# Two modulation slabs moved into former row buffers, root tables loaded by a constant's root, and a final scaling in two halves

**Trace summary.** How to read it: one execution, slowest core, us unless ns; L and a number is a source line. 1 busy time by engine, 2 the same in 40 slices (tenths; PEclk the granted TensorE clock), 3 DMA queues, 4 the chain that set the end, 5 groups by cost and what they waited for, 6 DMA issues and landing times.

```text
span 1740.2 us, 28793 instructions
## 1 busy us (share of the span) xinstructions
PE 1633.1 (94%) x11530; PEld 1463.8 (84%) x11530; DVE 1172.2 (67%) x1985; ACT 662.5 (38%) x1265; POOL 412.1 (24%) x327
## 2 busy tenths in 40 slices
PE   5999889996899899999999989989999999999997
PEld 3978679996898899998898547879988986989997
DVE  3565458985998596788888687655556447665554
ACT  3434323332433353333112137544334432354443
POOL 0563424442444543434443310000000000000000
PEclk7999999998999999999999999989999999999999
DMA  9568699999999999999999999865474430445442
GB/s 387 227 264 368 248 424 418 405 403 422 408 409 420 417 364 423 422 420 418 420 413 421 420 386 362 322 230 194 157 302 177 188 145 24 176 189 194 179 167 91
DMA packets 58162, 540.58 MB, mean 311 GB/s; under 512 B 6448, under 2 KB 6576, under 8 KB 7728
## 3 DMA queue, kind: packets, MB, share of 16 engines
q1 hardware_dynamic: 21024, 269.27, 39.2%
q0 software_dynamic: 37008, 269.50, 37.7%
HBM read 537.70 MB, written 1.05 MB: 310 GB/s over the span
## 4 chain that ended last, share of the span: by engine, by line
PE 54%; DMA 23%; DVE 13%; issue 7%; ACT 2%; POOL 1%; SPq 0%; POOLq 0%; DVEq 0%; ACTq 0%
PE psum L485 54%; DMA arena<-in_experts,idx_stage 17%; DVE arena L2335 4%; DMA ring<-in_w_ada 2%; DMA ring<-in_w_ffn 2%; DVE arena L2324 2%; DMA ring<-in_w_in 1%; POOL arena L1272 1%; DVE ring_r L1837 1%; DMA ring<-in_w_out 1%; ACT ring_r L1325 0%; DVE arena_r L1903 0%; DVE small L2324 0%; DVE arena L2443 0%; DVE x_t L2238 0%
## 5 line engine op out<-in xcount | busy, mean ns | idle before, releaser
L2324 DVE CUSTOM_DVE_ANT_0 arena<-arena 128x1024 f32<-128x1024 f32 x256 | 313.6, 1225 | 142.7 <-DMA arena<-in_experts,idx_stage 135.6
L1837 DVE TENSOR_TENSOR ring_r<-ring,ring_r 128x1024 fp32r<-128x1024 f32 (+1 forms) x216 | 258.6, 1214 | 213.5 <-ACT ring_r L1325 212.3
L1272 POOL DMA_INDIRECT arena<-in_experts,idx_stage x256 | 303.4, 1185 | 356.8 <-DVE arena L2335 152.1
L1325 ACT ACTIVATE ring_r<-ring 128x1024 fp32r<-128x1024 f32 (+1 forms) x216 | 222.8, 1047 | 194.6 <-PE psum L485 136.3
L485 PE MATMUL psum<-small_r,ring_r 128*128 128x256 f32 x1600 | 289.1, 284 | 5.9 <-DVE h_t_r L1925 4.1
L485 PE MATMUL psum<-small,arena 128*128 128x128 f32 x2080 | 252.4, 283 | 30.2 <-ACT small L1699 29.4
L485 PEld LDWEIGHTS psum<-small,arena 128*128 128x128 f32 x2080 | 247.6, 199 | 34.3 <-ACT small L1699 27.6
L485 PEld LDWEIGHTS psum<-small_r,ring_r 128*128 128x128 f32 x1600 | 246.8, 190 | 11.3 <-issue 10.8
L485 PE MATMUL psum<-h_t,ring 128*128 128x256 f32 (+1 forms) x1360 | 247.4, 340 | 2.1 <-ACT h_t L1581 2.1
L485 PEld LDWEIGHTS psum<-h_t,ring 128*128 128x128 f32 x1360 | 218.7, 191 | 24.8 <-issue 3.8
L485 PE MATMUL psum<-arena_r,ring_r 128*128 128x256 f32 x1552 | 227.2, 281 | 2.8 <-DVE arena_r L1903 2.8
(11 more groups left out here) (263 smaller groups left out, 1701.0 us busy)
## 6 DMA issues: line engine op xcount, KB each, us to landing
ring<-in_w_ffn SPq DMA_DIRECT2D x34, 2048.0 KB
ring<-in_w_in SPq DMA_DIRECT2D x31, 2048.0 KB, 11.1
ring<-in_w_ada SPq DMA_DIRECT2D x25, 2048.0 KB, 10.9
ring<-in_w_ffn SPq DMA_DIRECT2D x24, 1408.0 KB
arena<-in_w_ada SPq DMA_DIRECT2D x5, 2048.0 KB, 13.2
ring<-in_w_out SPq DMA_DIRECT2D x4, 2048.0 KB
ring<-in_peer_wq SPq DMA_DIRECT2D x4, 2048.0 KB, 18.2
ring<-in_p_ret SPq DMA_DIRECT2D x4, 2048.0 KB
```

Of the source, the lines that this page charges most:

```text
L1272: nc.gpsimd.indirect_dma_start(rows[slot % GBUF], None, dram["experts"], bass.IndirectOffsetOnAxis(ap=idx_stage[:, slot:slot + 1], axis=0) ...
L1325: nc.scalar.activation(upper(i), whole(i, ring), ACT.Copy).then_inc(hi_made, 1)
L1837: nc.vector.tensor_tensor(whole(i, ring_r), whole(i, ring), upper(i).bitcast(F32), ALU.subtract).then_inc(lo_made, 1)
L2324: step(nc.vector.tensor_tensor_reduce(u, u, h2[:, n // PER_TILE, :], 1.0, 0.0, ALU.mult, ALU.add, dots[:, n % 8, s:s + 1]), sem("dots"))
```

**Starting point.**

| what | value |
|---|---|
| median of 3 runs (lowest, highest) | 1745.73 us (1737.96, 1747.37) |
| profiled execution: own time, span | 1742.14 us, 1740.2 us |
| granted TensorE clock, mean of the span | 0.973 |
| busy over the span: TensorE, VectorE, ScalarE | 1633.1, 1172.2, 662.5 us |
| DMA over the span | 540.58 MB, 311 GB/s |
| 1030 to 1050 us: TensorE busy, DMA share, rate | 13.87 us of 20, 0.96, 388 GB/s |
| 1050 to 1074 us: TensorE busy, DMA share, rate | 23.44 us of 24, 0.93, 363 GB/s |
| 1112 to 1148 us: TensorE busy, DMA share, rate | 36.00 us of 36, 0.85, 317 GB/s |
| 1148 to 1163 us: TensorE busy, granted clock | 9.28 us of 15, 0.76 |
| 1163 to 1274 us: TensorE busy, DMA share | 110.85 us of 111, 0.46 |

**Reference program.**

```python
x = x + 0.5 * g1x * swiglu(modulate(rmsnorm(x, norm_ffn1), sh1x, sc1x), w13_ffn1, w2_ffn1)
...
qx, kx, vx, gx, fx, gax, gfx = project(modulate(rmsnorm(x, norm_mix), sh2x, sc2x), w_in)
...
x = x + g2x * merge(retention_out(o_x, gx, ...), fourier_branch(fx, p_four), gax, gfx, w_out)
x = x + 0.5 * g3x * swiglu(modulate(rmsnorm(x, norm_ffn2), sh3x, sc3x), w13_ffn2, w2_ffn2)
return rmsnorm(x, norm_final)
```

**Patch.** Slab 24 is loaded into the second gap buffer behind ring slab 4 of the tail, and slab 28 into the first behind ring slab 10. Neither is in the ring any more. Slab 23 and the `late` tables are issued behind ring slab 2 of the tail rather than behind slab 0. The row of slab 24 is multiplied after feed-forward slab 6, not 10. For the norms `x2` and `fin` ScalarE takes the root of a constant at an earlier place. VectorE's first two splits of `gf` stand ahead of the last residual of the feed-forward. At the end ScalarE multiplies x by the weight block by block, VectorE multiplies four blocks at a time by the reciprocal root, and two stores of 512 KB replace four of 256 KB.

```diff
 FG = 4
 MODS = [("w_ada", i) for i in range(12)] + [("w_ada_2", i) for i in range(18)]
 SPARE, GAP = 19, 22
-IN_ROWS, GATE_ROWS = {0: 23, 10: 24}, (25, 26, 27)
+IN_ROWS, GATE_ROWS = {0: 23, 6: 24}, (25, 26, 27)
+GAP_HOME, GAP_AFTER, LATE_AFTER = {22: (0, 1), 23: (1, 1), 24: (1, 2), 28: (0, 2)}, {0: 22, 2: 23, 4: 24, 10: 28}, 2
 ROW_GROUPS = [(0, 1, 2, 3), (4, 5, 6, 7), (8, 9), (10, 11), (12, 13, 14, 15), (16, 17, 18), (19, 20, 21),
               (22, 23, 24), (25, 26, 27), (28,), (29,)]
 IN_TURNS, OUT_TURNS = {}, {1: 7}
...
     first += [slab for i in range(4) for slab in peer(i)]
     context = ffn(1)[:REREAD] + ffn(1)[:ALONE] + ffn(1)[REREAD:] + proj("k") + proj("v")
     gf, ffn2 = proj("gf"), ffn(2)
-    row = lambda m: mods[m:m + 1] if m >= GAP + 2 else []
-    tail = []
-    for i in range(11):
-        tail += ffn(1)[i:i + 1] + row(IN_ROWS.get(i, 0))
-    for i in range(8):
-        tail += ffn(1)[11 + i:12 + i]
-    second = (gf[:1] + mods[28:29] + proj("f") + gf[1:] + [("p_four", i, SLAB) for i in range(2)] + proj("ga")[:1] + mods[25:26] + proj("ga")[1:] + mods[26:27]
+    tail = ffn(1)
+    second = (gf[:1] + proj("f") + gf[1:] + [("p_four", i, SLAB) for i in range(2)] + proj("ga")[:1] + mods[25:26] + proj("ga")[1:] + mods[26:27]
               + proj("q")[:1] + mods[27:28] + proj("q")[1:] + proj("k") + proj("v") + proj("g") + [("p_ret", i, SLAB) for i in range(4)]
               + [("w_out_2", i, SLAB) for i in range(2)] + ffn2[:1] + mods[29:] + ffn2[1:])
     at = list(itertools.accumulate(map(len, (first, context, tail))))
...
-    late_mods = {28: slabs.index(("w_ada_2", 16, SLAB)), 29: slabs.index(("w_ada_2", 17, SLAB))}
+    late_mods = {29: slabs.index(("w_ada_2", 17, SLAB))}

...
-        slab_free, spare_read = {}, {}
+        slab_free, spare_read, gap_read = {}, {}, {}

...
 
             def gap_mod_row(m):
 
-                pe.wait_ge(gap_landed[m - GAP], 16)
-                row_of(m, gap_slab[m - GAP])
+                home, load = GAP_HOME[m]
+                pe.wait_ge(gap_landed[home], 16 * load)
+                gap_read[m] = row_of(m, gap_slab[home]) or (group_done, len(groups))
 
             def mm(o, a, b, first, last):
                 return nc.tensor.matmul(o, a, b, start=first, stop=last)
...
-                    (gap_mod_row if rows[i] < GAP + 2 else mod_row_of)(rows[i])
+                    gap_mod_row(rows[i])

...
 
             tile_feed_forward("f1")
             squares_by_block("x2", summed=KD - 1)
-            late_mod_row(28)
+            gap_mod_row(28)
             split_feature("gf", 1, h_hi_of, h_lo, "act", need=norm_need(2))
             mod_turn(unturned.pop(0))
             split_feature("gf", 1, h_hi_of, h_lo, "act", start=1)
...
                     sp.dma_start(spare_slab[0], dram["w_ada_2"][MODS[SPARE + 2][1]]).then_inc(sem("spare_landed0"), 16)
                 if n == 0:
                     sp.dma_start(early[:], dram["early"]).then_inc(sem("early_landed"), 16)
-                if n == tail_at:
-                    for j in range(2):
-                        if j == 0:
-                            sp.wait_ge(sem("row_free_dve"), GBUF + SLOTS - GBUF + 2)
-                        else:
-                            sp.wait_ge(group_done, index["yt1_1"] + 1)
-                        sp.dma_start(gap_slab[j], dram["w_ada_2"][MODS[GAP + j][1]]).then_inc(gap_landed[j], 16)
+                if n - tail_at in GAP_AFTER:
+                    m = GAP_AFTER[n - tail_at]
+                    home, _ = GAP_HOME[m]
+                    if m == 22:
+                        sp.wait_ge(sem("row_free_dve"), GBUF + SLOTS - GBUF + 2)
+                    elif m == 23:
+                        sp.wait_ge(group_done, index["yt1_1"] + 1)
+                    else:
+                        sp.wait_ge(*gap_read[22 if m == 28 else 23])
+                    sp.dma_start(gap_slab[home], dram["w_ada_2"][MODS[m][1]]).then_inc(gap_landed[home], 16)
+                if n == tail_at + LATE_AFTER:
                     sp.wait_ge(sem("experts_added"), 1)
                     at = 0
                     for dst, w, s in ((late_decay, LATE_DECAY, "p m t i -> p (m t i)"), (dft, LATE_DFT, "p a s c -> p (a s c)"),
                                       (rope, LATE_ROPE, "p a t -> p (a t)"), (late_xi, LATE_XI, "p a t -> p (a t)")):
                         sp.dma_start(dst.rearrange(s), dram["late"][:, at:at + w]).then_inc(sem("late"), 16)
                         at += w
-            for i in range(KD // 2):
-                sp.wait_ge(sem("out_ready"), 2 * i + 2)
-                sp.dma_start(out[:, 2 * i * L:(2 * i + 2) * L],
-                             h_t[:, 2 * i:2 * i + 2, :].rearrange("p k t -> p (k t)")).then_inc(sem("stored"), 16)
-            sp.wait_ge(sem("stored"), 16 * KD // 2)
+            for i in range(2):
+                sp.wait_ge(sem("out_ready"), i + 1)
+                sp.dma_start(out[:, 4 * i * L:(4 * i + 4) * L],
+                             h_t[:, 4 * i:4 * i + 4, :].rearrange("p k t -> p (k t)")).then_inc(sem("stored"), 16)
+            sp.wait_ge(sem("stored"), 16 * 2)
 
 
         @block.gpsimd
...
                     turn_older(m)
                 if whole and unturned:
                     mod_turned(unturned[0])
+
+            def root_table():
+
+                nc.scalar.activation(stat[:, 14:15], eps, ACT.Sqrt)
 
             def norm_hi(tag, m, shift, names, sq=sq2, hi=h_hi, row=None, between={}, tokens=slice(0, L)):
 
...
             act.wait_ge(sem("late"), 64)
             tile_ff_act("f1")
             norm_hi("x2", 2, mod2_v[:, 3, :, 0], [f"f1_y{i}" for i in range(8)], row=28,
-                    between={k: (lambda k=k: out_block(k)) for k in range(KD - 1)} | {
-                        KD - 1: lambda: (out_block(KD - 1), split_until(tile_pieces + 1))})
+                    between={k: (lambda k=k: out_block(k)) for k in range(KD - 2)} | {
+                        KD - 2: lambda: (out_block(KD - 2), out_block(KD - 1), root_table()),
+                        KD - 1: lambda: split_until(tile_pieces + 1)})
             copy_out("gf0", flat(sig[:, 0:2, :]), ACT.Sigmoid)
             mod_turned(GROUP_AT[28])
             copy_out("gf1", flat(sig[:, 2:4, :]), ACT.Sigmoid)
...
                                      ACT.Copy).then_inc(sem("m_hi"), 1)
             norm_hi("x3", 3, mod2_v[:, 6, :, 0], [f"w2o{i}" for i in range(4)], row=29)
             split_ff_act("f2", {0: GROUP_AT[29]})
-            norm_hi("fin", None, None, [f"f2_y{i}" for i in range(8)])
+            def final_weight(k):
+
+                nc.scalar.activation(h_t[:, k, :], x_t[:, k, :], ACT.Identity,
+                                     scale=param("norm_final_2")[:, k:k + 1]).then_inc(sem("final_weighted"), 1)
+
+            norm_hi("fin", None, None, [f"f2_y{i}" for i in range(8)],
+                    between={0: root_table} | {k + 1: (lambda k=k: final_weight(k)) for k in range(KD - 1)})
+            final_weight(KD - 1)
             assert taken[0] == sum(g[1] == "act" for g in groups)
 
 
...
                         fade_scores(i - RH)
                     if i > 1:
                         add_square(after, i - 1, KD - 2)
+                    if i == KD - 1:
+                        split_until(tile_pieces + 1)
                     drain(STT(x_t[:, i, P:L], take(f"{tag}_y{i}")[:, 0:P], gate[:, i:i + 1], x_t[:, i, P:L],
                               ALU.mult, ALU.add))
 
...
             split_modulated("x1", 1, None, None, mod2_v[:, 0, :, 0], tokens=last_tile)
             v.wait_ge(sem("late"), 64)
             tile_ff_dve("f1", half_gate["x1"], "x2")
-            split_until(tile_pieces + 1)
             split_modulated("x2", 2, param("norm_mix_2"), mod2_v[:, 4, :, 0], mod2_v[:, 3, :, 0])
             for g in range(FG):
                 ahead(f"f{g}")
...
             split_modulated("x3", 3, param("norm_ffn2_2"), mod2_v[:, 7, :, 0], mod2_v[:, 6, :, 0])
             split_ff_dve("f2", half_gate["x3"], "fin")
             norm_reciprocal("fin")
-            for k in range(KD):
-                STT(h_t[:, k, :], x_t[:, k, :], param("norm_final_2")[:, k:k + 1], rstd[:], ALU.mult,
-                    ALU.mult).then_inc(sem("out_ready"), 1)
+            for i in range(2):
+                half = slice(4 * i, 4 * i + 4)
+                v.wait_ge(sem("final_weighted"), 4 * i + 4)
+                TT(h_t[:, half, :], h_t[:, half, :], rstd[:].unsqueeze(1).to_broadcast([P, 4, L]),
+                   ALU.mult).then_inc(sem("out_ready"), 1)
             assert taken[0] == sum(g[1] == "dve" for g in groups)
 
 
```

**Effect.** The kernel now needs 0.61% more time.

The changed kernel took 1753.86 us (median of 7 runs, 1751.29 to 1756.54) against 1744.39 us before (7 runs, 1737.83 to 1747.37). The ratio is 1.0061, with a 95% interval of 1.0042 to 1.0079: slower by about 10 us.

The account below looks back on a forecast made before the run. TensorE was taken to set the tail's pace, with transfers close behind. The terms 6.5 + 1 + 2 - 1.3 - 1.7 - 1 gave 5.5 us slower, 1751 us, in a range of 1738 to 1758 us.

Parts of the forecast that it names:

- main cause: Start of the tail: ring slabs 1 and 2 go ahead of slab 23 and the late tables, putting 4.2 MB more in front.
- The tables land, and TensorE resumes, 6 to 7 us later: Start of the tail: 4.2 MB more in front at about 0.4 MB/us, 2 us of idle queue refilled; counted as 6.5 us lost.
- TensorE is colder by about 1 us: Start of the tail: TensorE, resuming later behind the late tables, runs colder, costing about 1 us.
- Prefetched slabs save 1.3 us of small stalls: Start of the tail: ring slabs 1 and 2 are already in hand, which saves some 1.3 us of small stalls.
- Slab 24 between slabs 4 and 5 costs about 2 us: First feed-forward of the tail: slab 24's load now goes between ring slabs 4 and 5, costing about 2 us.
- The norm x2 gains 1.5 to 2 us, not the whole wait of 3.62 us: Norm x2: the 3.62 us wait for slab 28 goes, but two splits waiting for gf delay the last residual nearly 2 us.
- The end gains near 1 us: Kernel end: 1.28 us table load hidden, eight multiplications (3.25 us) become two (about 1.2 us), larger last store gives part back.
- The stated way to a faster kernel: Start of the tail: small tables overtake queued slabs, nothing is lost, prefetched slabs pay: 1738 us; faster by over 0.5% given 0.15.

**Why the prediction was right in its direction and its main cause, and too low in three terms.**

The main cause: two ring slabs, 4.2 MB, were issued ahead of slab 23 and the `late` tables, and ScalarE and VectorE wait for all of these tables ahead of the first feed-forward, long before anything uses them. TensorE stopped for 10.11 us inside slab 0 (1.06 us before), with the slab's second half in SBUF. With only that wait moved to the tables' first use the kernel took 1745.97 us instead of 1753.86; with only the order of issue put back it took 1746.66 us; and the kernel before with only the new order of issue took 1751.20 us against 1744.02. By the medians each says 7 to 8 us of the measured 9.5 us, and the last says 9.1 us by its ratio.

The forecast was 1751 us in a range of 1738 to 1758 us, with 0.55 on a change within 0.5%, 0.30 on slower and 0.15 on faster by more. It came out at 1753.86 us and 0.61% slower, inside the range, and beyond the 0.5% that had been thought likeliest, though the interval (0.42% to 0.79%) reaches below it. The kernel times below are medians; the terms are read from single profiled executions, and the changed kernel's was the slowest of its seven. Term by term:

- *The tables land, and TensorE resumes, 6 to 7 us later.* Right in kind, too low in size. From the first table's issue to TensorE's return it was 12.35 us before and 21.39 us after, so 9.0 us more. What failed is the forecast's own arithmetic: 4.2 MB at 0.4 MB/us are 10.5 us, and less 2 us of idle queue that would be filled 8.5 us, not 6 to 7 us. The idle time was about as forecast (a DMA share from 1018 to 1034 us of 0.87 before and 0.98 after, some 1.8 us), and the tables landed 15.3 to 17.6 us after issue instead of 7.6 to 8.5, which is 7.7 to 9.1 us more.
- *TensorE is colder by about 1 us.* Too low. The 12 matmuls between the pause and slab 23's row took from 1045.00 to 1047.97 us before and from 1055.31 to 1060.73 us after: 2.5 us more, at a granted clock of 0.50 from 1052 to 1058 us, which is the 1.2 GHz level, after 10.11 us without a matmul. The Trainium skill, "TensorE: Matmul & The Clock Gate", section "What's actually happening", names a state of 1.2 GHz when idle and one of 2.4 GHz when busy; by that the clocks of 0.50 to 0.53 read here are stretches spent wholly or nearly at the lower one, and the trace agrees.
- *Prefetched slabs save 1.3 us of small stalls.* Right: stalls of 0.44 and 0.78 us ahead of two slabs before, none in the kernel that had the new start and slab 24 in the ring.
- *Slab 24 between slabs 4 and 5 costs about 2 us.* This was the most mis-sized term. Slab 24 back in the ring (which moved slab 28's load as well) took 4.0 us off the changed kernel, and about 5.8 us off the kernel whose start was already put back. In the profile it was 3.33 us of waiting ahead of slab 5 and then 2.9 us of slower matmuls: with the wait, slab 5 took from slab 4's last pair of matmuls (1085.77 us) to its own (1097.75 us), 11.98 us, against 5.8 us for the slabs around it. In the three other kernels with this load it took 9.31, 11.05 and 11.23 us. The forecast's 2 us fall short of the wait alone and leave no room for the slower matmuls behind it.
- *The norm x2 gains 1.5 to 2 us, not the whole wait of 3.62 us.* The profile says 1.75 us (15.45 to 13.70 us from the residual of block 6 to the first `gf` product). The reason given, that the two moved splits wait for `gf` and hold the last residual back by nearly 2 us, shows too: 4.91 us between the last two residuals became 6.93 us. What the hold costs on the path is open between 0.3 and 2.3 us. That 1.75 us meets the forecast is luck of one execution: the same distance was 11.72, 11.96 and 12.00 us in three kernels with the same code here, a gain of 3.5 to 3.7 us, and 14.46 us in a fourth, a gain of 1.0 us. It went with the time from the residual of block 6 to the first copy of `gf`, which waits for its load: 2.5 to 2.8 us in those three, 3.50 us in the changed kernel and 4.25 us in the fourth.
- *The end gains near 1 us.* 10.51 us from the last residual to the end of the span became 9.62 us: 0.9 us. Of the 1.28 us table load some 0.5 us was on the path, as forecast: the root began 1.21 us behind the start of the last residual's square (1745.49 to 1746.70 us), and 1.73 us behind it before (1730.21 to 1731.94 us).

The stated way to a faster kernel, small tables that overtake the big slabs queued ahead of them, did not happen: none of the table transfers landed sooner than 15.3 us after its issue, while the modulation slabs took 12.1 to 16.9 us. The Trainium skill, "DMA: Bandwidth & Descriptors", section "Queues, rings and completion order", states that each DMA engine takes the descriptors of a ring in order, and that a semaphore's increment lands only after the earlier writes of that engine. The landing times of this trace agree.

The sum was 5.5 us against 9.5 us by the medians and 10.6 us by the ratio. In the two profiles the tail is 13.1 us longer from the first table's issue to the end (707.6 and 720.7 us), and the three terms that were too low make 8.2 us of that beyond their forecast (2.5, 1.5 and 4.2 us). The other terms were within half a microsecond in these two executions. Not foreseen, and small, were a stall of 0.78 us ahead of the first `w2` slab and 1.0 us less from the first `gf` product to the next projection's wait (110.9 us before, 109.9 us after). Most of what was missing from the sum is thus the slip in the first term and the slower matmuls behind both pauses. With both loading parts put back, what is left of the change took 1740.86 us against 1742.66 us, ratio 0.9987 (0.9969 to 1.0005), a gain that the runs cannot tell from none.

**What to carry to other kernels.**

In a queue that is full, moving a load forward moves every later one back. Before ring slabs go ahead of a shared table, look at who waits for the table and where it is first used; here moving that wait alone to the first use took 7.9 us off. An extra load of 2 MB between two loads of a three-slot ring made the second of them land about its own length later (12.55 us after issue, where the median of these loads with the extra one back in the ring is 7.8 us), although the same queue had stood idle for 6 us shortly before: then its buffer was still held by slab 23, and it stood behind ring slab 4 in program order. And the price of a pause of TensorE is the pause and what the slower matmuls behind it take: 10.1 and 2.5 us at the first place, 3.3 and 2.9 us at the second.

**What the runs showed of the hardware that had not been expected.**

- A wait of only 3.33 us of TensorE was followed by matmuls at a granted clock of 0.53 (1088 to 1094 us) in the changed kernel, but a wait of 3.31 us at the same place, in the kernel with the start put back, was not: its clock was 1.00 from 1084 to 1090 us. From the end of slab 4 to the end of slab 5 it took 11.98 us in the one execution and 9.31 us in the other (1080.03 to 1089.34 us), against 5.8 us without a pause: a price of 6.2 and of 3.5 us. With only the late wait moved, and with only the splits put back, the waits there were 3.67 and 3.47 us, the matmuls slowed about 1 us after they resumed (granted clocks of 0.67 from 1081 to 1084 us and 0.69 from 1090 to 1093 us), and the prices were 5.4 and 5.3 us.
- The start of the tail moved between profiled executions: by up to 7.6 us at the issue of its first slab (1018.08 to 1025.70 us), ahead of which the kernels do not differ, and by up to 8.4 us at the issue of the first table (1032.65 to 1041.07 us). That is the size of the effect that was looked for, so it took the medians of several runs and distances within the tail to see it.
